# One fp32 kernel of a hybrid HGRN2 and pooling backbone: the order in which weight pieces are rounded in the heads of a core's own tokens

### Which function is being tuned?

```python
def _hgrn2_gates(h, w_in, lb):
    f_f, f_b, i = split(h @ w_in[:, : 3 * HGRN_WIDTH], 3)
    for d, f_pre in enumerate((f_f, f_b)):
        f = lb[d] + (1.0 - lb[d]) * sigmoid(f_pre)
        out.append((_heads(1.0 - f), _heads(log(f))))       # key, log of decay
    return out[0], out[1], _heads(i)

def hgrn2_mixer(h, w_in, lb, gnorm_w, w_out, s0_f, s0_b):
    (k_f, lf_f), (k_b, lf_b), v = _hgrn2_gates(h, w_in, lb)
    q, z = split(h @ w_in[:, 3 * HGRN_WIDTH:], 2)
    q = _heads(silu(q)) * (HGRN_HEAD_DIM ** -0.5)
    o = gla_forward(q, k_f, v, lf_f, s0_f) + reversed gla_forward(...)   # chunks of 64
    o = rmsnorm(o, gnorm_w) * silu(z)
    return o @ w_out

x = x + gate * hgrn2_mixer(...)       # layer 0, 8 heads of 128
x = x + gate * pool_mixer(...)        # layer 1
return rmsnorm(x, final_norm_w)
```

### What was edited?

The rounding (ScalarE) and the cut (GpSimd) of the pieces move. In head h of 1 to 7 the kernel before rounds pieces 0 and 1 of panel PANEL_OWN + 2 + h between the logs of the gates and the exponentials `cv`, and pieces 2 and 3 at the head's end; all four are cut behind `q2` of head h. Now piece 3 of the panel before it (PANEL_OWN + 1 + h, that of head h+1) is rounded in the middle, and pieces 0 to 2 of PANEL_OWN + 2 + h at the end; behind `q2` the cuts are that piece 3 and then pieces 0 to 2. The last head does all four pieces of its panel as well. Ahead of the heads, four pieces move by a group or so, and the exponential of the last unit's keys is issued in group 68, ahead of its rounding.

```diff
@@ weight_pieces
-            if t in range(67, 70):
-                return [(PANEL_OWN + (t - 67) // 2, 2 * ((t - 67) % 2) + i) for i in range(2)]
-            if t == G_HEAD - 1:
-                return [(PANEL_OWN + 1, 2)]
-            return []
+            return {67: [(PANEL_OWN, 0), (PANEL_OWN, 1)], 68: [(PANEL_OWN, 2)],
+                    69: [(PANEL_OWN, 3), (PANEL_OWN + 1, 0)], 70: [(PANEL_OWN + 1, 1)],
+                    71: [(PANEL_OWN + 1, 2)]}.get(t, [])
@@ gpsimd, in head h
-                for q in {HEADS: (1,), HEADS + 1: (2, 3)}.get(h, range(4)):
+                if 1 <= h < HEADS:
+                    cut_rest(PANEL_OWN + 1 + h, 3)
+                for q in {HEADS - 1: range(4), HEADS: (1,), HEADS + 1: (2, 3)}.get(h, range(3)):
                     cut_rest(PANEL_OWN + 2 + min(h, HEADS), q)
@@ scalar, ahead of the heads
                 for k_u in units_at(KEY_TICK, t):
-                    key_exp(k_u)
+                    if k_u < len(UNITS) - 1:
+                        key_exp(k_u)
...
+                if t == NTICK:
+                    key_exp(len(UNITS) - 1)
                 for n, q in pieces[ahead:]:
                     cut_round(n, q)
@@ scalar, in head h, behind the logs of the gates
-                if h == 0:
-                    cut_round(PANEL_OWN + 1, 3)
-                elif h < HEADS:
-                    for q in range(2):
-                        cut_round(PANEL_OWN + 2 + h, q)
+                if h < HEADS:
+                    cut_round(PANEL_OWN + 1 + h, 3)
@@ scalar, at the end of head h
                 if h < HEADS:
-                    for q in range(0 if h == 0 else 2, 4):
+                    for q in range(4 if h == HEADS - 1 else 3):
                         cut_round(PANEL_OWN + 2 + h, q)
```

### What does the profiler show before the change?

The page is one execution under the profiler, slowest core; times in us unless marked ns, Lnnn a source line. Parts: engine busy times, 40 slices in busy tenths (PEclk is TensorE's granted clock), DMA queues, the critical chain, the costliest instruction groups (busy, mean ns, idle before and its releaser), DMA issues.

```text
span 755.6 us, 10972 instructions; the slowest of 8 cores (740.5 to 755.6 us)
## 1 busy us (share of the span) xinstructions
PE 707.5 (94%) x4004; PEld 524.0 (69%) x4004; DVE 501.2 (66%) x825; ACT 422.4 (56%) x808; POOL 337.2 (45%) x262
## 2 busy tenths in 40 slices
PE   4888699999999999999999999999999999989996
PEld 2555366777776767767776676769898888657964
DVE  2555796895977869879689624815676666572564
ACT  2334777467674453444535545536887887574623
POOL 0000148275292102002012373466878778979860
PEclk9999999999999999999999999999999999999998
DMA  8998607246070562543532252045644443686501
GB/s 211 259 270 247 229 28 240 95 122 186 29 224 27 196 200 106 196 140 113 196 111 84 84 138 85 1 135 179 175 130 130 132 132 113 153 251 189 175 1 56
DMA packets 37477, 108.96 MB, mean 144 GB/s; under 512 B 3504, under 2 KB 12976, under 8 KB 37424
## 3 DMA queue, kind: packets, MB, share of 16 engines
q1 hardware_dynamic: 37424, 108.26, 47.4%
HBM read 107.20 MB, written 1.05 MB: 143 GB/s over the span
## 4 chain that ended last, share of the span: by engine, by line
PE 46%; DVE 16%; DMA 12%; POOL 10%; ACT 7%; issue 7%; SPq 1%; DVEq 0%; POOLq 0%; ACTq 0%
PE bank L1572 11%; PE bank L1573 11%; PE bank L1582 10%; DMA raw<-w_pan 8%; POOL w_lo L623 4%; POOL w_lo L621 3%; DMA raw<-ada_late 3%; PE bank L1754 3%; PE bank L1592 2%; PE bank L1593 2%; PE bank L1596 2%; DVE e_t L1283 2%; DVE e_t L1276 2%; DVE acc L1188 2%; DVE g_t L1268 2%
## 5 line engine op out<-in xcount | busy, mean ns | idle before, releaser
L1572 PE MATMUL bank<-w_hi,h_hi 128*128 128x512 f32 x560 | 232.2, 415 | 3.9 <-ACT w_hi L732 2.7
L1573 PE MATMUL bank<-w_hi,h_lo 128*128 128x512 f32 x560 | 218.8, 391 | 0.0
L630 POOL TENSOR_TENSOR lf_lo<-e_t,lf_hi 128x512 bf16<-128x512 f32 x36 | 52.8, 1468 | 335.0 <-DVE lf_hi L1296 335.0
L732 ACT ACTIVATE w_hi<-raw 128x1024 fp32r<-128x1024 f32 x92 | 95.8, 1053 | 94.5 <-DMA raw<-w_pan 94.2
L1582 PE MATMUL bank<-w_lo,h_bf 128*128 128x512 bf16 x560 | 132.9, 380 | 1.1 <-DVE w_lo L1086 1.1
L1572 PEld LDWEIGHTS bank<-w_hi,h_hi 128*128 128x128 f32 x560 | 105.4, 188 | 33.2 <-ACT w_hi L732 3.8
L621 POOL TENSOR_TENSOR w_lo<-raw,w_hi 128x512 bf16<-128x512 f32 x84 | 114.3, 1361 | 27.2 <-ACT w_hi L732 21.0
L1573 PEld LDWEIGHTS bank<-w_hi,h_lo 128*128 128x128 f32 x560 | 105.3, 188 | 22.4 <-issue 0.7
L623 POOL TENSOR_TENSOR w_lo<-raw,w_hi 128x512 bf16<-128x512 f32 x84 | 117.8, 1403 | 0.0
L1582 PEld LDWEIGHTS bank<-w_lo,h_bf 128*128 128x128 bf16 x560 | 52.8, 98 | 58.7 <-issue 6.0
L1592 PE MATMUL bank<-h_hi,w_hi 128*128 128x256 f32 x320 | 82.4, 296 | 2.2 <-DVE zs L1382 2.2
(11 more groups left out here) (228 smaller groups left out, 1200.8 us busy)
## 6 DMA issues: line engine op xcount, KB each, us to landing
raw<-w_pan SPq DMA_DIRECT2D x92, 512.0 KB, 4.7
raw<-ada_late SPq DMA_DIRECT2D x36, 512.0 KB, 4.6
acc<-w_pan SPq DMA_DIRECT2D x20, 512.0 KB, 6.2
xt<-x_turn SPq DMA_DIRECT2D x18, 512.0 KB, 4.8
ada_ring<-ada SPq DMA_DIRECT2D x16, 512.0 KB, 11.7
xnat<-x_nat SPq DMA_DIRECT2D x16, 512.0 KB, 4.3
x<-x_nat SPq DMA_DIRECT2D x2, 512.0 KB, 6.1
wg<-w_grp SPq DMA_DIRECT2D x1, 1024.0 KB, 9.1
```

The lines of the kernel that those rows point to most:

```text
L630: pool.tensor_tensor(lf_lo[:, u % 2, :], e_t[:, u % 2, :], lf_hi[:, u % 2, :].bitcast(FP32), ALU.subtract).then_inc(s["f_lo"], 1)
L732: act.activation(w_hi[:, PANEL_BUF[n], 2 * q:2 * q + 2, :], raw(i).rearrange("p (k n) -> p k n", n=HALF), ACT.Copy).then_inc(s["hi_done"], 1)
L1572: pe.matmul(dst, hi[:, k, c], w_hi[:, b, k, :], start=(k == 0), stop=False)
L1573: pe.matmul(dst, lo[:, k, c], w_hi[:, b, k, :], start=False, stop=False)
```

### How long did it take before?

| | |
|---|---|
| median of 3 runs | 749.08 us (748.79 to 760.54) |
| profiled execution, its own time | 757.4 us |
| its span on the slowest core (core 3) | 755.6 us; the others 740.5 to 747.6 us |
| granted TensorE clock, by core | 0.995 to 0.999 |
| TensorE busy | 707.5 us (94%) |
| VectorE, ScalarE, GpSimd busy | 501.2, 422.4, 337.2 us |
| rounding of a piece, L732 (ScalarE) | 1.05 us; 94.2 us of idle time before its 92 instances end with the transfer |
| cut of half a piece, L621 and L623 (GpSimd) | 1.36 and 1.40 us |
| TensorE waits after 400 us: L1754 for the keys k_til (ScalarE) | 1.6 us, at 500.25 us |
| TensorE waits after 400 us: L1592 for zs (VectorE) | 2.2 us, 2.0 of it at 530.63 us |
| TensorE waits after 400 us: L1866 for qd (VectorE) | 3.1 us in 3 |

### What did the forecast say?

TensorE was taken to bound the heads. Five periods cost 15 us; entry (about 3 us) and extra cut (2.5 us), less the start's gain, make 16 to 17 us: about 766 us, 8 in 10 between 758 and 773.

### Faster or slower?

New time over old: 1.0406, so slower.

| | before | after |
|---|---|---|
| median | 750.35 us (748.79 to 760.54) | 785.2 us (781.03 to 812.69) |
| ratio of after to before | | 1.0406, 95% interval 1.0329 to 1.0482 |
| span of the slowest core (core 3 in both) | 755.6 us | 783.6 us |
| spans of the cores | 740.5 to 755.6 us | 773.4 to 783.6 us |
| granted TensorE clock, by core | 0.995 to 0.999 | 0.975 to 0.982 |

The medians are 34.9 us apart. The ratio, which is computed from the fast executions alone (812.69 us is a slow one), is 1.0406, some 30 us. The direction and the place were forecast; the size was not: 766 us was named, with 773 as its upper bound. The profiled execution of the kernel before took 757.4 us, 7 us over its median, so the two traces are only 28.0 us apart.

What follows compares the result with a forecast made beforehand.

Steps and rivals of the forecast that it cites:

- a loop of 19.8 us a head: In the heads: 4.5 us to the cut's end, 10.4 us on TensorE, 4.9 us to the next q2, instead of 16.8.
- a wait of about 3 us in head 2: At the entry, TensorE stalls about 3 us at head 2, waiting for the late cut.
- 4.5 us from q2 to the end of the cut: On GpSimd: from the start of q2 to the end of the first cut behind it, 4.5 us.
- TensorE's part of the loop: From the fourth piece's matmuls through the state products: 11.7 us, less a 1.2 us wait that goes, so 10.4.
- the way from the state products to the next q2: VectorE's six state steps, cc, an exponential and qd run in series, with handovers 4.9 us to the next q2.
- the five periods: Five head periods of 19.8 us instead of 16.8 were to cost 15 us.
- one more cut behind the last q2: On GpSimd, behind the q2 of the last head: an extra cut, costing 2.5 us.
- The gain ahead of the heads: Two waits freed, 1.6 us for the last keys and 2.0 us for zs: 3 to 4 us, once.
- the forecast loss of 16 to 17 us: Whole kernel: five periods, the entry and the extra cut, less what the start gives back, some 16 to 17 us.
- The way to the other side: In the heads: qd up to 2.2 us earlier, period near 17.5 us, about 750 us; chance of within 2%: 0.33.

### Why was the prediction wrong in its size?

The prediction said that the fourth piece of the next head's panel, cut behind q2, would make TensorE wait in each of heads 2 to 7 and close a loop of 19.8 us a head instead of 16.8. It named 766 us, 758 to 773. Measured were 785.2 us against 750.35, ratio 1.0406 (1.0329 to 1.0482), so the time lies outside its range.

**The main cause is the place of that cut.** GpSimd's q2 of head h waits for qd of head h; the cut stands behind q2; TensorE's first projection of head h+1 waits for the cut; and in TensorE's program the later projections of head h+1 and the state products of head h, which VectorE needs on its way to the next qd, stand behind that first projection. Each engine works its program in order, so the four orders make a ring. The trace shows six waits of TensorE for the cut, 19.6 us in sum, and 20.7 us a head instead of 16.8. With that one cut moved in front of q2, and everything else of the change left, the six waits were gone, a head took 15.6 us, the stretch behind the last head's q2 116.6 us instead of 125.5, and the kernel 0.9916 (0.9872 to 0.996) of the time before. The Trainium skill's page "PSUM — Partial Sum Buffer", section "Engine vs sequencer instructions", says that the queues of ScalarE, VectorE and GpSimd are strict FIFO; the trace agrees: in head 4 ScalarE had rounded the piece by 591.1 us, and GpSimd waited idle for qd until 596.0 and cut it only behind q2.

**Right: which wait, where, and the length of its parts outside TensorE.** The prediction had a wait of about 3 us in head 2 (measured 2.8) and near 3.5 us afterwards (measured 3.4). It had 4.5 us from q2 to the end of the cut (4.45 measured).

**Mis-sized: TensorE's part of the loop.** It was taken as 10.4 us, from a trace in which the clock was full, and measured 11.9 us. After each of these waits the granted clock went from 1.00 to 0.50, that is from 2.4 to 1.2 GHz, for some 3 us, with TensorE busy and on the loop's path; the sum had no term for that. With 26 matmuls put into each wait, whose result nobody uses, the clock stayed at 1.00, a head took 19.2 us instead of 20.7, and the kernel with these 156 matmuls more ran at a ratio of 1.0325 (1.0271 to 1.0379) to the kernel before, against 1.0406 without them (the intervals overlap, the times of a head do not: 19.2 us on all eight cores against 20.5 to 20.7). At 1.5 us for each of heads 2 to 7, that is some 9 us of the loss. The forecast's other parts were some 0.5 us too long (the way from the state products to the next q2 took 4.4 us, not 4.9), so the period of 20.7 us missed the forecast 19.8 by 0.9 us, and the five periods, +19.5 us against +15, by 4.5 us. The page of the Trainium skill "TensorE: Matmul & The Clock Gate", section "What's actually happening", tells of two states of the clock gate and says that activity releases the throttle. The trace agrees: windows of a microsecond inside such a stretch (602 to 604 us) read 0.50 and those clear of it 1.00; only those across an edge lie between.

**Left out: the rounding at the end of the last head.** The prediction counted one more cut behind the last q2 (2.5 us), and had no term for ScalarE's order there. The last head rounds four pieces at its end, the fourth waited 7.1 us for its transfer, and it stood in front of the scale factors for head 6's output, for which TensorE then waited 4.2 us and worked at half clock for some 6 us. With that rounding alone moved one iteration later, the wait and the half clock were gone and the stretch from the last q2 to the end was 118.0 us instead of 125.5: 7.5 us that the sum had not. It is the late cut again that makes this rounding dear: its transfer needs the slot which that cut gives back, and with the cut in front of q2 and the rounding left in its place, the wait was gone as well.

**The gain ahead of the heads: the number on one core, not the cause.** The prediction gave 3 to 4 us, once, for two waits of TensorE that go, 1.6 us for the last keys and 2.0 us for zs. On the slowest core q2 of head 1 did come 4.8 us earlier, 2.3 of it by q2 of head 0, and both waits were gone. But the kernel with only the part ahead of the heads lost the wait for the keys and gained nothing that shows: a ratio of 0.9989 (0.9928 to 1.0049), and q2 of head 1 at 533.2 us against 532.7 by the means of eight cores. In the changed kernel that mean is 530.3, and the 2.5 us lie between the q2 of heads 0 and 1, 13.1 us apart on every core instead of 15.3 to 15.6. So what was gained there came from the new order in the heads; which of its moves gave it was not taken apart.

**Mis-sized: the base.** The forecast's 16.8 us a head and its two waits are rows of the slowest core of an execution that took 757.4 us, while its 766 us was counted from a median of 749.08. On the eight cores of that execution a head took 16.0 to 16.8 us, mean 16.3, and the two waits were 0.3 to 1.6 and 0.7 to 2.0 us. The ring sets the time of a head in the changed kernel, 20.5 to 20.7 us on all cores, whatever it was before, so a head of 16.3 us loses 4.3 us and not 3.9.

Between the two traces of the slowest core the misses of 4.5 us in the periods and 7.5 us behind the last head make 12: with them the forecast loss of 16 to 17 us becomes 28 to 29, and the traces differ by 28.0. The forecast time missed by more, 785.2 against 766, and the other 7 us are the base: the trace before stood 7 us over the kernel's median.

The way to the other side that the prediction named, a loop near 17.5 us because qd comes earlier, did not happen with this order. Its ingredient was real: with the second rounding gone from in front of cv, cc no longer waits its 2.2 us, and once the cut was out of the ring a head took 15.6 us on all eight cores, against 16.0 to 16.8 before.

### What carries over to other kernels?

When an operation moves on an in-order engine, ask what stands in front of it now, what that waits for, and whether the operation's reader comes, in its own engine's program, ahead of the work which that wait needs: then the move closes a loop across engines, and its price is paid in every turn. A wait on TensorE of about 3 us is not priced by its length alone; here each was followed by some 3 us at half the clock, which cost another 1.5 us. Before a sum is built on the slowest core of one execution, compare that core with the others and that execution with the median. And read the last turn of a loop by itself, since there the moved work meets another order and another transfer.

### What did the runs show of the hardware?

- Waits of 2.8, 3.4 and 4.2 us on TensorE were followed by half clock; a wait of 1.96 us in the kernel before was not (1.00 from 526 to 536 us). Behind the wait of 3.37 us that ended at 600.55 the fall came after the work had gone on for somewhat under a microsecond, but the delay was not the same each time (behind the waits that ended at 559.0 and 621.3 us, the windows from 560 to 561 and from 621 to 622 us read 0.61 and 0.83); full clock came back while TensorE was busy (0.71 from 604 to 605 us, 1.00 from 605). In the wait of 4.2 us it came while TensorE was still idle (0.72 from 669 to 670 us, no matmul in it).
- GpSimd's cuts of half a piece took 1.22 us from start to start where VectorE was idle, and more in some places where it was busy: 1.66 and 1.76 us long in the kernel before at 613.6 and 615.2 us, but 1.28 us at 610.9, where VectorE was busy as well. VectorE's asum, too, took 0.4 to 1.4 us. That some of their operations slow each other fits the rows; no run here took it apart.
